# Silu of the long convolution's norm moved behind the return to channel order, with a new order of turns

## The edit

The product with the norm's factor goes straight into the bf16 tile `g.Gp[d % 2]`, which the return's matmuls read; it now waits until the return of chunk `d - 2` has read that tile. The Silu is taken on the way out of PSUM, in channel order: one operation a chunk with weight and bias as pointers to one number a partition, in place of four a chunk ahead of the return. All eight chunks leave PSUM through ScalarE; before, four did, and four through VectorE. Weight and bias move from the table sorted by phase to that of plain vectors. The lists of turns and of banks are other ones for the whole kernel.

```diff
@@ tensor_program, out_half and mixer
-                        pe.wait_ge(*(act_mix if k % 2 else dve_mix)("conf", si, sid, k - 8))
+                        pe.wait_ge(*act_mix("conf", si, sid, k - 8))
...
-                    b = bank(("conf", si, sid, d), act_mix if d % 2 else dve_mix, "conf", si, sid, d)
-                    pe.wait_ge(*act_mix("silu", si, sid, d))
+                    b = bank(("conf", si, sid, d), act_mix, "conf", si, sid, d)
+                    pe.wait_ge(*dve_mix("t", si, sid, d))
@@ scalar_program, mixer
-                for d in range(10):
-                    if d < 8:
-                        yield
-                        tables(SILU)
-                        act.wait_ge(*dve_mix("t", si, sid, d))
-                        if d >= 2:
-                            act.wait_ge(*pe_mix("back", si, sid, d - 2))
-                        for f in range(4):
-                            ins = act.activation(out=g.Gp[d % 2][:, f, :jn], in_=groups(g.c[d][:, :n])[:, f, :], func=AF.Silu,
-                                                 bias=phased[:, 2, d, f:f + 1], scale=phased[:, 1, d, f:f + 1])
-                        ins.then_inc(*act_mix.up("silu", si, sid, d))
-                    if d >= 3 and d % 2:
-                        yield
-                        act.wait_ge(*pe_mix("back", si, sid, d - 2))
-                        act.activation(out=by_phase(g.big[:, 6 + d, :n]), in_=phases(ps[bank_of["conf", si, sid, d - 2]][:, :n]), func=AF.Copy).then_inc(
-                            *act_mix.up("conf", si, sid, d - 2))
+                for d in range(8):
+                    yield
+                    tables(SILU)
+                    act.wait_ge(*pe_mix("back", si, sid, d))
+                    act.activation(out=by_phase(g.big[:, 8 + d, :n]), in_=phases(ps[bank_of["conf", si, sid, d]][:, :n]), func=AF.Silu,
+                                   bias=V("conf_ln_b", d), scale=V("conf_ln_g", d)).then_inc(*act_mix.up("conf", si, sid, d))
@@ vector_program, mixer
-                for d in range(-2, 10):
+                for d in range(-2, 8):
...
-                        dve.tensor_tensor(out=cg, in0=cg, in1=for_groups(g.rstd, jn), op=ALU.mult).then_inc(*dve_mix.up("t", si, sid, d))
-                    if d >= 2 and d % 2 == 0:
-                        yield
-                        dve.wait_ge(*pe_mix("back", si, sid, d - 2))
-                        dve.tensor_copy(out=by_phase(g.big[:, 6 + d, :n]), in_=phases(ps[bank_of["conf", si, sid, d - 2]][:, :n])).then_inc(
-                            *dve_mix.up("conf", si, sid, d - 2))
+                        if d >= 2:
+                            dve.wait_ge(*pe_mix("back", si, sid, d - 2))
+                        dve.tensor_tensor(out=g.Gp[d % 2][:, :, :jn], in0=cg, in1=for_groups(g.rstd, jn), op=ALU.mult).then_inc(*dve_mix.up("t", si, sid, d))
```

`BANK_TURNS` and all four lists in `TURNS` are replaced. Their beginnings, as an example:

```diff
-    "012345012340512345010102435435043504504504501243501243021354213405321212142142051342051320541320541320513420134520352140352104530145230142"
+    "012345012345012345012345012345012345012345012345012345012345012345012345012345012345012345023502351402354102534025342015342015342015342013"
...
     "tensor": turns(
-        "a10b4a6b4a6b4a6b8ab9a7mb6m2bmb2m5b8a8mama7b4ab2a5ba6b3a2ma2mbab4ab4a7b4a10b6a3b2a5b4a3b7ab3a4b4a5b6a5b2a3b2a2b4a2b2aba5ba3b3ab7a8b11ab2a2b"
+        "a8b8a2baba11b6ab5aba10bmb9abamb3m2bm3ama8bab8m2a2mb2aba3b2abab3ab3a2ba9mamabab3aba3ba2ba2b3a10ba5b7a6b7ab8a8b14a8babababab2a2ba2b2ab2ab2ab"
```

More of the change, by code:

```diff
@@ L28 @@
 BANK_TURNS = (
-    "012345012340512345010102435435043504504504501243501243021354213405321212142142051342051320541320541320513420134520352140352104530145230142"
-    "513513405140231540231231235412504123104120543120431204305305423425142154354013540252512521315321514024345301243043053450312401042140412405"
-    "312405312405312405310532534210321534012534013401304104251302451302413024530125430125430153153153123521352154545432153245345345231452314502"
-    "340125342534234203521521403153240531431250431204350124351240351240352050104302514324324323203232323253510435143514325105410510313254025410"
@@ L33 @@
[L33 to L36, removed]
@@ L37 @@
-    "054213421053420142153421543024350204302130451302415234012351321531240254052450240253140253140253140253145310254130421534201534201534205341"
-    "201524013524013524013524015324105342103542103521035210353535325323241035241041304132054132013013501351403251420135413250134")
+    "012345012345012345012345012345012345012345012345012345012345012345012345012345012345012345023502351402354102534025342015342015342015342013"
+    "420315420351420351423501423052134051234051243120543125043125043125032452014352052104351403512403540123501352401010101013254013251235123514"
@@ new lines @@
+    "023514023514023514021403524105321405321405321453042513042513041253041253402153402154023140523140523140523140523140523140231402315402315402"
+    "315402315402315402315402315402315402315402315402315402315402310452314021501342501324501324501324501324501324501324501324501324501324501324"
+    "501324501324501325013250413250413250413250413520134502134201250341250413250413254312054320154250432501432501425140251450143501243015243015"
+    "304215024135024135023102341052341234123410540541054104105234105234105234105234512034512034501234501234501352041350241352014350241350241350"
@@ new lines @@
+    "241305241305241305241305241305241305241305241305241305241305241305241305241305241305241302453012453012453012450312540312540312540312540312"
+    "540312540312540312540312540312540312540312540312540132541302541302541320534210534215302153420154320154320154021354025413052134052130451320"
+    "415320531453012453120453120451230451051320453210423150423232323152304152305230523054123054123054123054125340132450213450213450213450213450"
+    "241530125432015432015432014532014532014532014532014532014532014532014532014532014532014532014532014532014532014325014235014")
@@ L57 @@
     "tensor": turns(
-        "a10b4a6b4a6b4a6b8ab9a7mb6m2bmb2m5b8a8mama7b4ab2a5ba6b3a2ma2mbab4ab4a7b4a10b6a3b2a5b4a3b7ab3a4b4a5b6a5b2a3b2a2b4a2b2aba5ba3b3ab7a8b11ab2a2b"
-        "5a13baba3b2ababa2b2a2b2abab2ab8aba7b4a5b2a4b6a13babab2a3b8s3asasabs2asab7ab6a2babab6a3b3sa5s5a11babab2ab4a5b7a2b2sb14sbsba3sb2a5sa8b4a4bsb"
-        "3sb2s2b5a3b2a8ba6b5a2bab10a3sa2s3a3bs4b2sb5a9b6ab4ab9a3ba11b4ab2ab5a9b3a2ba5bab6a6b2ab4a2b2a7bab9a7ba9b8a7b2a6b2ab10ab4a4b4a2b5a8b9a5ba6ba"
-        "4b3a2b3aba5bab5a3b12aba9b2a5b2a2b3a4baba4b11a8b6a12b4a4ba7ba5b2a4b2ab22ab4a3b6aba7b2a6bab3a5b4a8b5a2b16a3bab3a4ba9b4abab4a2b4ab2a4b2a3ba4b"
@@ L62 @@
-        "aba4b2ab3ab6a7b3a2ba8b3a5b3a2b2a6b14a4ba5ba4b3a4b6a4b18a10ba6b4ab4a3b9a9b3a4b4a2ba8b6a3b7a3b2a5b7a6b2a3b4a3b6a2b4a5ba6b7a7b5ab2a2b11a9ba5b"
-        "3aba3b2a3baba3b4ab5ab3a7b5a7bab7a11ba5b2a2b6ab3ab4a3b3ab8a5b6a8b3aba6b3a5b3ab2a9b10a3b8ab2a5b3a7b2ab2a2b2ab7ab7aba7b7a6b2a3b7ab"),
-    "scalar": turns(
[L65 to L72, removed]
@@ L73 @@
-    "vector": turns(
[L74 to L79, removed]
+        "a8b8a2baba11b6ab5aba10bmb9abamb3m2bm3ama8bab8m2a2mb2aba3b2abab3ab3a2ba9mamabab3aba3ba2ba2b3a10ba5b7a6b7ab8a8b14a8babababab2a2ba2b2ab2ab2ab"
@@ new lines @@
+        "4ab3a9ba3babab11a3ba19b3abababab12ab4a7b3aba4b3ab2abab2a12baba3ba4b8sb7s2b2sb6asas2asababababsas2ab4sa3babsa2basab3a2ba5b4a5b6a9sb8ab10a2s"
+        "2a2sab5sb3a15s2b8sbsa2b3a9baba2b2abab2asab2ab6sba2ba5s2absb3sbsbs2ba4ba3b4a2ba2ba3b2a2bab3a2b6a2b2a2ba19ba2b11a3b7a7b4a6b4ab7a7bab4a4ba7b6"
+        "aba3ba5bab10a2ba2b7a4b3a4b3a3b3a2baba2b11aba13ba2b6a2b2a2b5ab3a2b5a11b2aba4b3aba2ba5b3abab13a7baba5babab5a8ba3b2a8b10abab3ab2ab3ababababab"
+        "abab3a2ba2ba2ba2b3a18bab5ab2a4b14ab7a5bababa2b4aba2baba2babab2a2ba2b3a2b3a5b2aba4b5a2bab2ab3a6bab3a5ba14b7aba4b7a2ba3b4ab3ab12ababab2a2bab"
@@ new lines @@
+        "aba5baba2b4a3ba5bab2a5bab2ab11a7b3a6ba9b7a5bab9a4b6a2ba5b2ab4ab10a2ba2bab3ababa2ba3baba4baba6ba3b5a3b13a22b2ab9a2bab5ab4a5ba2b3aba10ba5ba3"
+        "ba7b3a2b2a4babab2ab22ab2ab2aba2baba2ba2b3a7b2a2b2a4b2a7b2a4b8ababa3baba2bab3a2b4a4b21a2b3aba2ba7b2a9bab12"),
+    "scalar": turns(
+        "a7ia2b9aba6b3ab3a4m3am5bmb4abmbm2bm3ama4b4mababm2abab3a6m2ababa4ba4bab2ab2abab3aebebc2acbc2e2bc2abc4ab2f2d2bd3e2ac2acf2c3bd2bd3fdfbd6e2ac2"
+        "acbc3bae2f2c2ad2bcdc3fdfd2adbdbe2d4c2abc3e2cf2c2ae2c4d2c2bcdf2c3d3fd2bcdfd3a11dad2ad3a2dab2ab2ab8ababa3ba2ba3b3a3bab2ab2ab2ababa8ba2babab1"
+        "0sb3sb4asasa4babsa2b3sa3baba2babsabab2ab2ab3a2ba2b3a5b4sb5asa2b3sba7sb5saba5bababababa2ba2ba2sbababasb4sbsbababa2b2aba2bababab3ababa10b6ab"
+        "3a4b2a3babababa3ba4b3ab3a2b3ae2b2c2babc3e2bac2b2c4f2abad2bdf2d2e2bc2d2bacdc3d3e2af2bc2ad2bcd2cdcdcf2bd2bde2f2d3ac2abc3e2cac2ac4d2bad4e2f2b"
+        "c2d2bcdc2efdced2fc2bd2f2dcd3c3d3cd3a2da8ba2bab3ababa2b3ab2ab2a2baba2ba2bababab2ab2abab2a3ba6ba3b2a4b12abab2aba3ba3baba2baba2ba2bab3ab2ab2a"
+        "b3aba6ba2b7ab4a3bab2ababa2b2a2b2aba2ba3b3a2ba4ba3ba2b2a2bab2abab2ab2aba3ba2b4a3b4ab6ab2a2ba3bab2aba3ba4ba3ba4bab4ab2ab2ab2ab2ae2b2c2acbc2e"
```

(19 more changed lines are left out.)

## The computation

```python
def token_mixer(h, conv4_buf, lru_h0, conv31_buf, p):
    z = h @ p['w_in']                                   # [x | gelu gate | value | gate]
    ...
    y_lru = jax.nn.gelu(z_g) * lru
    glu = z_v * jax.nn.sigmoid(z_gate)
    c, new_conv31 = causal_dwconv(glu, conv31_buf, p['conf_conv_w'], p['conf_conv_b'])
    y_conf = jax.nn.silu(layernorm(c, p['conf_ln_g'], p['conf_ln_b']))
    out = jnp.concatenate([y_lru, y_conf], axis=-1) @ p['w_out']
```

## Baseline

| | before |
|---|---|
| time, median of 3 runs | 2019.74 us (2019.08 to 2023.34) |
| span of the profiled execution (slowest core; its own time 2023.34) | 2023.4 us |
| PE busy | 1840.2 us (91%), x14744 |
| DVE busy | 872.7 us (43%), x1989 |
| ACT busy | 1005.5 us (50%), x1975 |
| ACT table loads | 141, 180.9 us |
| PE's mean granted clock on this core | 0.952 |
| chain of work that ended last | PE 77%, DMA 6%, DVE 6%, ACT 6%, issue 4% |

### One profiled run, no edit

How to read it: one execution, slowest core, us unless ns; L and a number is a source line. 1 busy time by engine, 2 the same in 40 slices (tenths; PEclk the granted TensorE clock), 3 DMA queues, 4 the chain that set the end, 5 groups by cost and what they waited for, 6 DMA issues and landing times.

```text
span 2023.4 us, 41715 instructions; the slowest of 8 cores (2007.6 to 2023.4 us)
## 1 busy us (share of the span) xinstructions
PE 1840.2 (91%) x14744; PEld 1205.6 (60%) x14744; DVE 872.7 (43%) x1989; ACT 1005.5 (50%) x1975; POOL 220.6 (11%) x421
## 2 busy tenths in 40 slices
PE   5999899789899989999779999989999987999993
PEld 2565567555577766767556566656656755556661
DVE  2130667855342142077755521142126786543203
ACT  3222567786533331268787621341146888772121
POOL 1110111101212111011100010001110110000100
PEclk9999999879899989999989999999999998999996
DMA  9795978905999899659835466375764872544612
GB/s 184 135 155 93 153 115 145 149 12 95 184 153 172 148 184 175 115 83 164 146 60 112 88 98 109 64 168 96 123 113 69 148 131 44 86 82 76 111 34 71
DMA packets 78073, 234.92 MB, mean 116 GB/s; under 512 B 8080, under 2 KB 25360, under 8 KB 77456
## 3 DMA queue, kind: packets, MB, share of 16 engines
q0 software_dynamic: 60048, 208.53, 62.8%
q1 hardware_dynamic: 17824, 23.71, 4.0%
HBM read 428.78 MB, written 13.38 MB: 219 GB/s over the span
## 4 chain that ended last, share of the span: by engine, by line
PE 77%; DMA 6%; DVE 6%; ACT 6%; issue 4%; SPq 0%; DVEq 0%; ACTq 0%; POOL 0%; POOLq 0%
PE ps L413 47%; PE ps L467 15%; PE ps L563 5%; DMA TX_b<-x_in 3%; DMA ring<-taps 3%; PE ps L530 2%; PE ps L435 1%; PE ps L428 1%; ACT L189 1%; DMA ring<-wgu 1%; PE ps L422 1%; PE ps L517 1%; PE ps L506 1%; DVE x_a L1030 1%; DVE yg_a L1028 1%
## 5 line engine op out<-in xcount | busy, mean ns | idle before, releaser
L413 PE MATMUL ps<-yg_a,ring 128*128 128x384 bf16 x2976 | 515.9, 332 | 8.7 <-ACT Cp_a L792 7.4
L413 PE MATMUL ps<-yg_b,ring 128*128 128x384 bf16 (+1 forms) x2976 | 449.6, 309 | 2.5 <-ACT TX_a L839 2.2
L413 PEld LDWEIGHTS ps<-yg_a,ring 128*128 128x128 bf16 x2976 | 294.6, 99 | 207.7 <-issue 20.6
L413 PEld LDWEIGHTS ps<-yg_b,ring 128*128 128x128 bf16 x2976 | 289.5, 98 | 144.0 <-issue 3.4
L1040 DVE TENSOR_TENSOR big_b<-Cp_b,ps 128x384 bf16<-128x384 f32 (+1 forms) x132 | 66.5, 508 | 306.5 <-PE ps L413 241.3
L189 ACT ACT_TABLE_LOAD x141 | 180.9, 1283 | 3.5 <-PEq L225 1.1
L792 ACT ACTIVATE Cp_b<-ps 128x384 f32<-128x384 f32 (+1 forms) x132 | 59.4, 455 | 244.1 <-PE ps L413 217.4
L467 PE MATMUL ps<-big_a,ring 128*128 128x384 bf16 x1056 | 179.6, 326 | 0.0
L792 ACT ACTIVATE Cp_a<-ps 128x384 f32<-128x384 f32 x132 | 63.4, 490 | 201.2 <-PE ps L413 170.9
L467 PE MATMUL ps<-big_b,ring 128*128 128x384 bf16 (+1 forms) x1056 | 161.3, 308 | 0.0
L1040 DVE TENSOR_TENSOR big_a<-Cp_a,ps 128x384 bf16<-128x384 f32 x132 | 71.0, 551 | 195.7 <-PE ps L413 146.7
(11 more groups left out here) (269 smaller groups left out, 2485.4 us busy)
## 6 DMA issues: line engine op xcount, KB each, us to landing
ring<-wgu POOLq DMA_DIRECT2D x132, 512.0 KB, 11.1
ring<-wd POOLq DMA_DIRECT2D x66, 512.0 KB, 9.0
ring<-win POOLq DMA_DIRECT2D x48, 512.0 KB, 9.5
ring<-taps POOLq DMA_DIRECT2D x48, 512.0 KB, 8.5
ring<-wout POOLq DMA_DIRECT2D x24, 512.0 KB, 11.2
ring<-kTs POOLq DMA_DIRECT2D x16, 512.0 KB, 9.9
ring<-vs POOLq DMA_DIRECT2D x16, 512.0 KB, 10.6
ring<-taps POOLq DMA_DIRECT2D x24, 256.0 KB, 6.5
```

What stands on the lines that cost most here:

```text
L413: ins = pe.matmul(out, l, m, start=(k == 0), stop=(k == n - 1))
```

## Expected

TensorE was taken to bound the whole span, but to wait for Silus where the change acts. Half a's 6.7 us a pass, 20 in three, cut to 13 to 14, with nothing for the turns, gave 2006 us, range 1992 to 2022.

## On the chip

Run time went down by 3.1%.

The changed kernel takes 1959.37 us (median of 4 runs, 1955.80 to 1963.29), the kernel before 2021.54 us (4 runs, 2019.08 to 2025.84). The ratio is 0.9692, with a 95% interval from 0.9672 to 0.9713: 62 us faster, and outside the predicted range. The profiled execution took 1957.62 us.

The account below looks back on a forecast made before the run.

Parts of the forecast that it names:

- What bounds the kernel there: Ahead of half a's return TensorE, which bounds the whole span, waits 30.5 us in 18 waits for the Silu.
- The sum for half a: Half a's returns: an earlier start and a shorter period, together 6.7 us a pass, 20 us in three passes.
- The start: Half a, first pass: the return starts behind the norm's first product (407.12) instead of at 410.92, 3.8 us earlier.
- The period: Half a's eight returns, first pass: 14.45 us at 1.8 a chunk become 11.5 at 1.44, 2.9 us less.
- The term of 1.44 us a return: Half a's returns: the matmuls' 1.44 us sets the period, above ScalarE's 1.05 and VectorE's two operations of 0.55.
- The part kept: Two thirds of the 20 us, 13 to 14; the rest becomes waits for all eight Silus and a table load.
- Half b: Half b's returns: next to nothing gained, since they lie beside half a's projection.
- The new turns, the step that failed: New order of turns over the whole kernel: can't be priced from the rows, nothing on average, several us either way.
- The rival: Whole kernel slower: finer alternation adds table changes and 12 mixer stalls of 2 us, 24 us, about 2030 us; chance 0.16.

## Review

### Why the prediction was wrong

The prediction gave 2006 us, 14 us less than the 2019.74 us then known for the kernel before; the measured gain is 62 us (1959.37 against 2021.54).

**The main cause.** 42.8 of the 67.8 us by which the mean span of the eight cores fell lie in the three stretches from the long convolution's norm sums to the end of the output projection, and they need both halves of the change at once. The moved Silu under the old turns makes these stretches 8.3 us shorter (222.9 to 214.6); the new turns under the old code make them 6.6 us longer (229.5); together they make them 42.8 us shorter (180.1). The moved Silu takes TensorE's wait for ScalarE away, and the new turns fill the place with half a's products only, keeping half b's recurrence off VectorE until the returns are out. With just three of its steps put back in two passes the stretches grew by 11.9 us. Up to half a's last return each half of the change saves some on its own: 77.8 us became 63.3 with the moved Silu alone, 62.5 with the new turns alone, 37.3 with both. It is behind that return that either alone gives the gain back: 145.1 us became 151.3 and 167.0, but 142.8 with both. The other 25 us are the turns' own: 16.3 behind the last matmul and 13.7 between the mixers, less 4.7 elsewhere; with the moved Silu alone each of these parts stays within 1.3 us of before, and with the new turns alone 16.3 and 12.6 us of it are there.

**What bounds the kernel there.** The prediction said that TensorE waits 30.5 us for the Silus ahead of the return. Right: that wait is gone, with 1.0 us for VectorE's product and 4.1 us for a bank that ScalarE empties left.

**The sum for half a.** It claimed 6.7 us a pass, 20 us in all: 3.8 from an earlier start, 2.9 from a shorter period. With the new code alone, half a's last return came 14.5 us earlier in three passes. The start is well met: it comes 3.6, 3.5 and 3.5 us earlier. The period is not: it gave 3.9 us in three passes instead of 8.7, as half b's recurrence on VectorE, which had been hidden beside the Silus (from 407.97 us on in the first pass of the kernel before), became the next wait (18.7 us). In the full change half a's last return came 40.5 us earlier (77.8 to 37.3). The term of 1.44 us a return was mis-sized too: it is a duration at a granted clock of 0.50, and with TensorE kept busy (granted clock 1.00) a return took 0.76 to 0.88 us. Nor do the matmuls alone set the period. In the first pass a pair of returns starts every 2.4 us, as a return and ScalarE's Silu behind it take turns over a PSUM bank, and that Silu takes 1.20 us and not the 1.05 of the prediction. Over the three stretches nearly the same matmuls took 184.1 us before and 169.8 after.

**The part kept.** It kept two thirds, 13 to 14 us, as the rest would turn into other waits. For the code alone that was too much: 8.4 us were measured. That a part is lost again held: 6.2 of the 14.5 us went behind half a's last return. Where it is lost did not: the largest wait there was half b's projection for half b's own Silus (6.0 us), while half a's projection, which the prediction named, waited 0.6 us for its last Silus in the first pass.

**Half b.** It said that half b gives next to nothing. For the kernel as a whole that is so: behind half a's last return the stretches changed from 145.1 to 142.8 us. But under the new turns half b's returns are as exposed as half a's (14.0 us of waits for its Silus with the old code), so the moved Silu was needed there as well: behind half a's last return the stretches take 167.0 us without it.

**The new turns, the step that failed.** It gave them "nothing on average and several us either way", and added them to the code's gain as if the two were independent. Alone they are worth 10.7 us (the mean span falls by 14.8): 16.3 us are gained at the end and 12.6 between the mixers, 6.6 are lost in the stretches and 7.7 at the start. At the end the old list had half a's last sum of squares behind half b's last projection, and moving just that sum and its factor took 10.9 us off (2011.02 against 2021.88). That was to be read from the kernel before: VectorE had stood idle for 58.38 us before its first closing operation for half a, which started under 5 us behind the last projection, with 18 us of closing work for both halves still to do. With the moved Silu they are worth some 54 us (2013.49 to 1959.37, across two series). A list of turns is fitted to durations: when the code changes which engine is slowest in a stretch, the old list hides the gain, and the price of code and list can't be added up.

**The rival.** The strongest way to be slower was more table changes and 12 new stalls from finer alternation. Table loads fell from 141 to 131, and TensorE's idle time in the three stretches from 38.8 to 10.3 us.

**What stays open.** Which of the new turns saves the 13.7 us between the mixers wasn't tried (9.4 of them lie between the second and the third), nor which costs some 6 us at the start. Under the new turns one Silu in place of four, still ahead of the return, makes the stretches 28.2 us shorter and its place behind the return another 21.2; the moved Silu with four small operations wasn't tried, so these shares hold for that order of steps only.

### What to carry to other kernels

When a wait of the busiest engine is taken away in a kernel with fixed instruction order, look at once for what the freed engine will wait for next: here it was another stream's work in the helper engine's list, and of 62 us only 8.4 showed until the lists of all engines were changed together. Moving steps in the lists of one or two engines can be worse than nothing, as with half b's recurrence moved on VectorE and ScalarE alone (2034.90 against 2028.45 us). Read the end of the timeline separately: one misplaced step there was worth 10.9 us in 2022, with no change of code.

### What the hardware showed that I had not expected

The Silu behind the return costs more than the one ahead of it. Both take 384 columns with two pointers; ahead of the return, as one operation in place of four under the new turns, it took 707 ns (median); behind it, from PSUM and written by phases:

```profile
L888 ACT ACTIVATE big_a<-ps,vecs_sb x24: 1153/1196/1224, 406.6 to 1642.2; 128x384 bf16<-128x384 f32 x24
```

The copy with the same pattern and no pointers took 1014 ns before (median), a square of 384 columns from PSUM to bf16, written in order, 491 ns. So the pattern costs about half a microsecond an operation. The kernel points to the writing side: the PSUM bank is read column after column (`phases`), and only the output takes every fourth column (`by_phase`). No run changes the output's pattern alone. Four small Silus a chunk (1.54 us) still cost ScalarE more, even without the copy (1.01 us).

A wait costs TensorE twice. With three VectorE steps put back, TensorE's idle time in the three stretches rose by 6.8 us (10.3 to 17.1) and its busy time for the same matmuls by 5.1 (169.8 to 174.9), at a granted clock of 0.95 in place of 0.98.
